# Encoder-layer kernel: norm rows of feed-forward tiles 3 to 15 transposed by DMAs instead of TensorE, first down rows reordered

### Which function is being tuned?

```python
h = _rmsnorm(x, g_ffn_pre)
f = (jax.nn.silu(h @ w_ffn_gate) * (h @ w_ffn_up)) @ w_ffn_down
x = x + _rmsnorm(f, g_ffn_post)
return x + jax.nn.sigmoid(x @ w_ple_gate) * (pe @ w_ple)
```

### Which lines change?

SyncE transposes the normed rows of tiles 3 to 15 with one DMA a tile, from `hb` into `hT2`. It waits for the rows (`hb_done`) and for the last up matmuls of the group that still reads `hT2`. VectorE then multiplies the tile's columns of `hT2` by the weights in place, with the same operand `gcol` as before. Whoever waited for TensorE's transposes as the sign that an `hb` is free now waits for the DMA's landing (`hb_read`). Tiles 0, 1, 2 and 16 stay with TensorE. In group 0 TensorE does chunks 0 to 13 of tiles 0, 1 and 2 first and then the rest of each; VectorE takes norms 3, 4 and 5 ahead of the residuals of tiles 0 to 2; ScalarE makes the squares of tiles 4 and 5 ahead of `ffn_squares(0)`. On SyncE's queue the next group's first transpose stands behind the store of the last tile of the group before, ahead of that tile's `xs_load`, and the others behind it.

```diff
--- before.py
+++ after.py
@@ -311,7 +311,7 @@
             out += [("norm", u) for u in now] + [("down", t)]
             after = after[len(now):]
         if g == 0:
-            out = [("norm", 3), ("down", 0), ("down", 1), ("norm", 4), ("norm", 5), ("down", 2)]
+            out = [("norm", 3), ("norm", 4), ("norm", 5), ("down", 0), ("down", 1), ("down", 2)]
         return out
 
 
@@ -328,6 +328,7 @@
 
     X1_SP = (0, 1, 2, 4, 5)
     DMA_T = 14
+    N2_DMA = range(3, 16)
     HALF = 255
 
     P = PsumCounts()
@@ -369,6 +370,7 @@
         ld_xs = [sem("ld_xs%d" % i) for i in range(3)]
         st_y = [sem("st_y%d" % i) for i in range(3)]
         ld_p = [sem("ld_p%d" % i) for i in range(2)]
+        ld_hT = [sem("ld_hT%d" % i) for i in range(2)]
         ld_x2T = sem("ld_x2T"); ld_pT = [sem("ld_pT%d" % i) for i in range(2)]; ld_ck = sem("ld_ck"); ld_vsc = sem("ld_vsc"); ld_spx = sem("ld_spx"); st_kv = sem("st_kv")
 
         d_ident = sem("d_ident"); d_gcol = sem("d_gcol"); d_wpl = sem("d_wpl"); d_clear = sem("d_clear"); d_rsb = sem("d_rsb"); d_bias = sem("d_bias")
@@ -392,6 +394,17 @@
         def hb_done(n):
 
             return (d_hb, n + 1) if n < 4 else (a_hb, n - 3) if n < 20 else (g_hb, n - 19)
+
+        def hT_landed(t):
+
+            return ld_hT[t % 2], 16 * ((t - 3) // 2 + 1)
+
+        def hb_read(n):
+
+            if n - 17 in N2_DMA:
+                return hT_landed(n - 17)
+            key = ("n1", n) if n < 17 else ("n2", n - 17)
+            return full[P.bank(key)], P.filled(key)
 
         block = stack.enter_context(nc.Block())
 
@@ -762,9 +775,8 @@
                         ple_rows(PR_AT[g][c])
                 for what, t in down_order(g):
                     if what == "norm":
-                        if t == 5:
-                            down(2, 0)
-                        norm_transposes("n2", t, 6 + GROUPS[g + 1].index(t) % 2)
+                        if t not in N2_DMA:
+                            norm_transposes("n2", t, 6 + GROUPS[g + 1].index(t) % 2)
                     elif t == 16:
                         ple_transposes(14)
                         down(16, 0)
@@ -772,16 +784,14 @@
                         down(16, 1)
                     elif t == 0:
 
-                        for u in (0, 1):
+                        for u in (0, 1, 2):
                             for hf in range(2):
                                 down(u, hf, 0, 14)
                         for hf in range(2):
                             down(0, hf, 14)
-                    elif t == 1:
+                    elif t in (1, 2):
                         for hf in range(2):
-                            down(1, hf, 14)
-                    elif t == 2:
-                        down(2, 1)
+                            down(t, hf, 14)
                     else:
                         down(t, 0)
                         down(t, 1)
@@ -808,7 +818,7 @@
                     src = xn[0]
                     act.wait_ge(*((ld_x1, 16 * (X1_SP.index(t) + 1)) if t in X1_SP else (ld_x1g, 16 * (t - len([u for u in X1_SP if u < t]) + 1))))
                 if n > 1:
-                    full_of(("n1", n - 2) if n - 2 < 17 else ("n2", n - 19))
+                    act.wait_ge(*hb_read(n - 2))
                 act.activation(out=hb[n % 2][0:rows, :], in_=src[0:rows, :], func=AF.Square, scale=1.0 / 32.0,
                                accum_out=stats[0:rows, c:c + 1]).then_inc(a_sq[kind], 1)
 
@@ -1048,11 +1058,9 @@
                     if c in next_at and after:
                         row_squares("n2", after[next_at.index(c)])
                 late = after[len(next_at):]
-                for t in late[:1]:
+                for t in late:
                     row_squares("n2", t)
                 for t in GROUPS[g]:
-                    if t == 1:
-                        row_squares("n2", late[1])
                     if t == 16:
                         ple_copy(14)
                         ple_cast(15)
@@ -1082,6 +1090,12 @@
             def norm_cols(kind, t):
                 rows = rows_of(t)
                 key = (kind, t)
+                if kind == "n2" and t in N2_DMA:
+                    a = 128 * GROUPS[[g for g in range(6) if t in GROUPS[g]][0]].index(t)
+                    dve.wait_ge(*hT_landed(t))
+                    dve.tensor_tensor(out=hT2[:, :, a:a + 128], in0=hT2[:, :, a:a + 128],
+                                      in1=gcol[2][:].unsqueeze(2).to_broadcast([128, 8, 128]), op=ALU.mult).then_inc(d_hT["n2"], 1)
+                    return
                 full_of(key)
                 if kind == "n1":
                     a, b_ = slot_cols(t)
@@ -1441,7 +1455,7 @@
                 rstd(kind, t)
                 pool.wait_ge(g_rs[kind], t + 1)
                 if n > 1:
-                    full_of(("n1", n - 2) if n - 2 < 17 else ("n2", n - 19))
+                    pool.wait_ge(*hb_read(n - 2))
                 pool.tensor_tensor(out=hb[n % 2][0:rows, :], in0=src[0:rows, :], in1=stats[0:rows, c + 4:c + 5].to_broadcast([rows, 1024]),
                                    op=ALU.mult).then_inc(g_hb, 1)
 
@@ -1560,6 +1574,14 @@
                 sp.wait_ge(st_x1[t % 2], 16 * (9 if t == 2 else t // 2 + 1))
                 sp.dma_start(out=xs2[t % 3][0:rows_of(t), :], in_=sc_x[t, 0:rows_of(t), :]).then_inc(ld_xs[t % 3], 16)
 
+            def norm_transposes(t):
+                g = [g for g in range(6) if t in GROUPS[g]][0]
+                a = 128 * GROUPS[g].index(t)
+                sp.wait_ge(*hb_done(17 + t))
+                last = ("u", g - 1, NFC - 1)
+                sp.wait_ge(full[P.bank(last)], P.filled(last))
+                sp.dma_start(out=hT2[:, :, a:a + 128], in_=hb[(17 + t) % 2][:], transpose=True).then_inc(ld_hT[t % 2], 16)
+
             def ple_transposes(t):
 
                 sp.wait_ge(ld_p[t % 2], 16 * (t // 2 + 1))
@@ -1623,14 +1645,23 @@
             x1_load(4)
             xs_load(0)
             xs_load(1)
+            norm_transposes(3)
             x1_load(5)
+            norm_transposes(4)
+            norm_transposes(5)
             xs_load(2)
             for g in range(1, 6):
+                ahead = [t for t in (GROUPS[g + 1] if g < 5 else ()) if t in N2_DMA]
                 for t in GROUPS[g - 1]:
                     if t < DMA_T:
                         ple_transposes(t)
                     y_store(t)
+                    if t == GROUPS[g - 1][-1]:
+                        for u in ahead[:1]:
+                            norm_transposes(u)
                     xs_load(t + 3)
+                for u in ahead[1:]:
+                    norm_transposes(u)
             for t in (14, 15):
                 y_store(t)
             for h in range(2):
```

### Where does the old version spend its time?

How to read it: one execution, slowest core, us unless ns; L and a number is a source line. 1 busy time by engine, 2 the same in 40 slices (tenths; PEclk the granted TensorE clock), 3 DMA queues, 4 the chain that set the end, 5 groups by cost and what they waited for, 6 DMA issues and landing times.

```text
span 843.4 us, 13178 instructions; the slowest of 8 cores (836.1 to 843.4 us)
## 1 busy us (share of the span) xinstructions
PE 780.3 (93%) x5108; PEld 471.0 (56%) x5156; DVE 346.3 (41%) x751; ACT 288.7 (34%) x736; POOL 210.1 (25%) x278
## 2 busy tenths in 40 slices
PE   2779999979799999899999999999999998999997
PEld 1567666655555555455554555555554676466643
DVE  3374877775484541232223322232232323242125
ACT  1365677766353231222221222122231223122123
POOL 1175676645351112300131002210030003200010
PEclk9798999999999999999999999999999999999999
DMA  8899799932319979462230142102230124113001
GB/s 152 173 211 189 135 207 226 226 108 75 120 66 187 201 151 220 91 102 66 72 129 1 41 104 86 51 17 68 70 104 1 16 69 120 41 42 82 1 2 62
DMA packets 57326, 86.12 MB, mean 102 GB/s; under 512 B 22632, under 2 KB 38890, under 8 KB 57265
## 3 DMA queue, kind: packets, MB, share of 16 engines
q0 software_dynamic: 22800, 32.02, 23.8%
q1 hardware_dynamic: 33457, 52.62, 20.5%
q10 hardware_dynamic: 1008, 0.65, 0.3%
HBM read 89.01 MB, written 17.66 MB: 126 GB/s over the span
## 4 chain that ended last, share of the span: by engine, by line
PE 70%; DMA 10%; POOL 6%; issue 5%; DVE 4%; ACT 4%; SPq 0%; ACTq 0%; POOLq 0%; DVEq 0%
PE PS L603 16%; PE PS L580 16%; PE PS L587 16%; PE PS L678 6%; PE PS L562 5%; DMA wd_c<-w_down 3%; PE PS L424 3%; POOL Pn L1433 2%; DMA wA<-w_in 2%; PE PS L668 1%; POOL stats L1392 1%; PE PS L407 1%; DMA xn<-sc_x 1%; DMA pT<-pbf 1%; DMA rb_scratch<-rsb 1%
## 5 line engine op out<-in xcount | busy, mean ns | idle before, releaser
L580 PE MATMUL PS<-hT,wg 128*128 128x384 bf16 (+2 forms) x1056 | 180.5, 314 | 5.6 <-DVE hT L1099 3.4
L587 PE MATMUL PS<-hT,wu 128*128 128x384 bf16 (+2 forms) x1056 | 179.2, 313 | 0.8 <-DVE actT L1226 0.8
L580 PEld LDWEIGHTS PS<-hT,wg 128*128 128x128 bf16 x1056 | 102.6, 98 | 63.7 <-DVE hT L1099 3.9
L587 PEld LDWEIGHTS PS<-hT,wu 128*128 128x128 bf16 x1056 | 103.3, 98 | 55.5 <-DVE actT L1226 1.0
L1226 DVE TENSOR_TENSOR actT<-PS,sg 128x384 bf16<-128x384 f32 (+2 forms) x116 | 60.2, 519 | 157.3 <-PE PS L587 144.9
L906 ACT ACTIVATE sg<-PS 128x384 f32<-128x384 f32 (+2 forms) x116 | 53.2, 458 | 150.5 <-PE PS L580 124.0
L424 PE MATMUL PS<-hT,wA 128*128 128x256 bf16 (+1 forms) x576 | 78.0, 293 | 7.7 <-DVE hT L1099 3.1
L1235 DVE SCALAR_TENSOR_TENSOR PS<-PS,stats,gb 128x1024 f32<-128x1024 f32 x16 | 20.7, 1291 | 128.5 <-POOL stats L1392 128.5
L1389 POOL TENSOR_SCALAR stats<-stats 128x1 f32<-128x1 f32 (+1 forms) x50 | 11.6, 232 | 247.1 <-ACT hb L812 104.6
L1433 POOL TENSOR_TENSOR Pn<-Sb,stats 128x768 bf16<-128x768 f32 (+3 forms) x36 | 47.4, 1317 | 98.4 <-DVE stats L1189 97.1
L424 PEld LDWEIGHTS PS<-hT,wA 128*128 128x128 bf16 x576 | 58.5, 104 | 21.3 <-issue 7.3
(11 more groups left out here) (170 smaller groups left out, 969.1 us busy)
## 6 DMA issues: line engine op xcount, KB each, us to landing
xn<-x_p SPq DMA_DIRECT2D x16, 512.0 KB, 7.3
xr<-x_p SPq DMA_DIRECT2D x16, 512.0 KB, 6.6
sc_x<-xr SPq DMA_DIRECT2D x16, 512.0 KB, 8.0
xn<-sc_x SPq DMA_DIRECT2D x16, 512.0 KB, 4.0
xn<-sc_x POOLq DMA_DIRECT2D x11, 512.0 KB, 3.9
y_p<-xn SPq DMA_DIRECT2D x11, 512.0 KB, 2.6
wg<-w_gate POOLq DMA_DIRECT2D x4, 1024.0 KB, 16.1
wu<-w_up POOLq DMA_DIRECT2D x4, 1024.0 KB, 22.7
```

The lines of the kernel that those rows point to most:

```text
L580: m = pe.matmul(PF[gbank][:, 0:n], wg[blk][:, k, cc:cc + 128], hT2[:, k, 0:n], start=(k == 0), stop=(k == 7))
L587: m = pe.matmul(PF[ubank][:, 0:n], wu[blk][:, k, cc:cc + 128], hT2[:, k, 0:n], start=(k == 0), stop=(k == 7))
```

### How long did it take before?

| | us |
|---|---|
| device time, median of 3 runs | 847.25 |
| lowest and highest of them | 846.17, 866.51 |
| span of the profiled execution, slowest core (core 2) | 843.4 |
| spans of the eight cores | 836.1 to 843.4 |
| median span of cores 0 to 3, of cores 4 to 7 | 838.1, 838.5 |
| mean granted TensorE clock by core | 0.982 to 0.986 |

### Did it help?

Run time went down by 1.1%.

The changed kernel takes 0.9887 of the time of before, 95% interval 0.9856 to 0.9918, so 9.6 us less of 846.2 (predicted 10.5).

A forecast was written before the change was run, and what follows sets the result against it. TensorE, busy 93% of the 843.4 span, bounds the kernel. Gains 4.4 (transposes) + 6.8 (group 0) - 0.3 - 0.4 (allowed stalls) = 10.5 give 832.9; with 3.85 from span to median run, 836.8. Range 834 to 844.

The forecast's parts named there:

- Transposes off TensorE, 1.3 + 1.3 + 0.9: Boundaries of groups 1 to 3: without transposes 28.5 is left of each, giving back 1.3, 1.3 and 0.9.
- Group 0, 5.5 and 1.3: Boundary of group 0: no transposes and no stall give 5.5; the slow start of gate/up going gives 1.3.
- Group 4: Boundary of group 4: 0.9 given back, 0.3 allowed for stall; a wait over 1 at tile 16 would refute it.
- VectorE's order in group 0: Tile 5 is multiplied by 350 to 351, TensorE wants it at 354.0: margin 3; a boundary over 31 would refute it.
- Rival B: Boundary of group 0 keeps a stall of 2.0, plus 1.3 from the low clock; time 841; chance 0.22.
- Landing times: SyncE's transposes land in 3.6 to 4.2 in groups 1 to 4, and in up to 15 for tile 3.
- Rival C: Group 0: w_pg's load starves tile 5's transpose, TensorE stalls 11.5; slower, 850; chance 0.08.
- Gate/up stretches, "no change": Gate/up stretches of groups 1 to 5 stay as they were; growth there would show the prediction wrong.

The follow-up runs named there:

- run 1: Changed kernel with DMA transposes for tiles 6 to 15 only, group 0 keeping its old order and TensorE transposes; 0.9951 of the time of before.
- Run 2: Changed kernel without DMA norm transposes: TensorE makes all of them, group 0 keeps the changed order; 0.9944 of the time of before.
- Run 4: Changed kernel, but SyncE issues tile 14's residual load and tile 15's transpose only after tile 16's rows have landed; 0.984 of the time of before.
- run 6: Changed kernel with tile 5 late on purpose: SyncE first sends its rows through one more transpose and waits for its landing; 853.43, one execution.
- run 7: Changed kernel with tile 5 late on purpose and other PSUM banks for the first chunks of group 1; 851.58, one execution.
- run 3: Changed kernel, but in group 0 tile 0's residual precedes tile 5's multiply and GpSimd makes its root ahead of the loads; 0.9836 of before.

### Why was the prediction right, and where it missed?

Forecast 836.8 with a range of 834 to 844; 0.9887 of before's 847.25 is 837.7. The sum held in part by luck. Of the 10.9 that the median core gained, about 3.6 is groups 1 to 3, as forecast, and 6.4 is group 0, for 6.8; group 4 lost 0.3 where 0.6 was to be gained, and from group 5's gate/up on there came 0.7 that I had at nothing, so that two misses nearly cancel. (Medians of parts don't add up exactly.) Step by step:

- **Transposes off TensorE, 1.3 + 1.3 + 0.9.** Shown: 28.3 to 28.5 in each later three-tile boundary, and in run 1 by itself.
- **Group 0, 5.5 and 1.3.** Shown: 28.3 to 28.5 on six cores of the changed kernel, 28.7 on a seventh, full clock after it. The 33.98 was core 2's, which waited for w_down; the median core took 33.4 before and lost 1.5 to the low clock, so it gained 4.9 + 1.5. Run 2 shows that all but the 1.3 of the transposes is the order, which the prediction had not split.
- **Group 4: this step missed.** I had 0.9 less with 0.3 of new stall. From the end of gate/up the boundary is 20.2 to 21.7, 20.6 in the median of the cores, against 20.3 before: 0.3 more instead of 0.6 less. TensorE waits at tile 16 for 0.9 to 2.2, over 1 on six of eight cores, which was to show the prediction wrong there. I looked for the price in the landing of tile 14's transpose, which took 3.1 and was in time, and gave only 0.3 of stall to the load of tile 16's rows beside it: that load took 5.2 to 6.4 by core instead of 3.7 to 4.6. And I took the row of core 2, whose load was the shortest; on core 5 it took 4.5 before. Run 4 shows it.
- **VectorE's order in group 0: a wait left out.** I measured TensorE's margin against tile 5's multiply (3 us), but with all norms ahead of the residuals the first gate/up also waits for tile 0's residual, 2.5 later (runs 6 and 7). On core 5 that residual ended at 356.66 and TensorE, with its down work done at 328.09 + 28.49 = 356.58, started at 356.81: it cost 0.2. On six cores it ended 0.6 to 1.9 ahead of TensorE's start. On core 3 the stall was 3.47, about 1.0 of it tile 5's own lateness and the rest the residual, and the low clock came after it; its boundary of 32.13 is past the 31 that was to show the prediction wrong. Rival B, with 2.0 of stall and 1.3 of low clock, happened there, on one core of eight. The sum came out because the other cores just made it, and because the late core wasn't the last one in the profiled execution.
- **Landing times.** Tile 3 lands 10.5 to 14.4 after issue (I had 9.5 to 14.5). In groups 1 to 4 I had 3.6 to 4.2 for every tile; the first of a group lands in 3.0 to 4.7, the second in 4.3 to 5.1, the third in 5.3 to 5.9, and tile 15 in 5.8 to 6.9. The margins of 3 and more took that up. Tile 5 lands in 4.8 to 5.3, not 3.6, because tile 6's rows and w_pg are loaded right behind it: 3.1 in run 3, where they come later.
- **Rival C** had the landing about right (17.3 for 17.8) and didn't happen: tile 5's transpose is issued a microsecond ahead of w_pg. Run 6 is close to C, and its stalls of 13.4 to 19.5, for C's 11.5, hold the 2.5 of tile 0's residual that C lacked.
- **Gate/up stretches, "no change".** Group 5's took 56.9 to 57.5 by core before and 56.5 to 56.8 after. Before, TensorE waits there once for a transpose of side-input rows, 0.75 on core 5; the output store ahead of it on SyncE's queue landed in 3.3 before and 2.6 after. Run 2 has the longer stretch on most cores, run 1 the shorter, so it goes with the DMAs of the later groups. Why that store lands sooner stays open.

### What carries over to other kernels?

When work leaves the busiest engine for another one's queue, list for the first instruction behind the boundary everything that it waits for, PSUM banks included: here the buffer that was watched was ready, and the bank was not. A transfer of many small packets was cheap alone here and landed five times later beside a load of weights, so its place in time counts for more than its length: issue it ahead, or hold the other back until it has landed. And a stall at a boundary may be gone by reordering alone, so try that before moving the work.

### What did the runs show of the hardware?

- A DMA transpose of 128 x 1024 bf16 between two SBUF tiles landed in 3.1 us alone, in 4.8 to 5.3 (once 7.5) with the loads of tile 6's rows and of w_pg issued within a microsecond behind it, in 10.5 to 14.4 beside w_down's last third, and in 16.9 to 18.2 when issued 3.9 to 5.3 behind w_pg's load (run 6). SyncE's record of the issue was 1.2 in most, up to 5.9 for tile 4 in group 0, and 1.3 to 1.7 in run 6's longest: it doesn't tell the landing.
- VectorE's multiply of 1024 bf16 a partition by one weight per 128 took 1.22 from SBUF in place, and 1.21 from PSUM: nothing gained or lost by leaving PSUM.
- Stalls of 3.4 on TensorE ahead of group 1 were followed by first 16 gate/up matmuls of 3.93 to 4.29 instead of 2.60 on all cores of before (granted clock 0.65 on core 2). After run 6's stalls of 13.4 to 19.5 they took 4.40 to 5.08 (on core 1 5.07 at a granted clock of 0.50, the lower level of 1.2 GHz throughout). After run 4's stalls of 1.1 and 0.9 they took 2.60 at a granted clock of 1.00.
